# Five modulation blocks instead of eight on VectorE, row sums of y in four parts, y sent out by three engines

**Profiler page.** How to read it: one execution, slowest core, us unless ns; L and a number is a source line. 1 busy time by engine, 2 the same in 40 slices (tenths; PEclk the granted TensorE clock), 3 DMA queues, 4 the chain that set the end, 5 groups by cost and what they waited for, 6 DMA issues and landing times.

```text
span 991.2 us, 23553 instructions; the slowest of 8 cores (979.6 to 991.2 us)
## 1 busy us (share of the span) xinstructions
PE 859.6 (87%) x10690; PEld 506.7 (51%) x10690; DVE 318.8 (32%) x587; ACT 153.5 (15%) x306; POOL 31.7 (3%) x51
## 2 busy tenths in 40 slices
PE   1966689999988889976899899999998998988985
PEld 0423357778777634533456576545444444444443
DVE  0173233777776447888611300000000000000001
ACT  1211124412221152104010110010000000000000
POOL 1200000000000210100000000000000000000000
PEclk9977889999999899987789999999999999999998
DMA  8999998999999799999689999999999999999993
GB/s 269 326 327 330 319 314 265 298 293 299 294 303 291 242 313 301 315 342 314 216 261 324 317 319 329 325 326 335 324 335 326 334 322 339 322 336 325 330 331 121
DMA packets 88021, 303.72 MB, mean 306 GB/s; under 512 B 10054, under 2 KB 14115, under 8 KB 87922
## 3 DMA queue, kind: packets, MB, share of 16 engines
q1 hardware_dynamic: 86114, 297.97, 93.0%
q0 software_dynamic: 1520, 4.02, 1.4%
q10 hardware_dynamic: 288, 0.23, 0.1%
HBM read 300.31 MB, written 1.93 MB: 305 GB/s over the span
## 4 chain that ended last, share of the span: by engine, by line
PE 49%; DMA 35%; DVE 9%; ACT 3%; issue 3%; SPq 1%; DVEq 0%; ACTq 0%
DMA RW<-in_weights 35%; PE PB L1382 13%; PE PB L1386 6%; PE PB L1463 6%; DVE AV L961 5%; PE PB L1464 5%; PE PB L1465 5%; PE PB L1321 4%; PE PB L1473 2%; PE PB L1438 1%; DVE XP L1008 1%; PE PB L1504 1%; ACT AB L648 1%; PE PB L1701 1%; SPq L541 0%
## 5 line engine op out<-in xcount | busy, mean ns | idle before, releaser
L1382 PE MATMUL PB<-RW,H 128*32 128x256 f32 x2816 | 186.8, 382 | 19.5 <-DMA RW<-in_weights 15.5
L961 DVE SCALAR_TENSOR_TENSOR AV<-RW,CS,AV 128x512 f32<-128x512 f32 x240 | 162.1, 744 | 7.3 <-DMA RW<-in_weights 7.2
L1154 DVE TENSOR_SCALAR FS<-PB 128x256 f32<-128x256 f32 x19 | 8.1, 425 | 404.2 <-PE PB L1386 404.2
L1382 PEld LDWEIGHTS PB<-RW,H 128*32 128x32 f32 x2816 | 83.1, 109 | 95.2 <-DMA RW<-in_weights 53.0
L1386 PE MATMUL PB<-RW,H 128*32 128x256 f32 x1408 | 108.8, 379 | 0.0
L1382 PE MATMUL PB<-RW,ACTV 128*32 128x256 f32 x1408 | 93.6, 383 | 13.6 <-DMA RW<-in_weights 13.2
L1463 PE MATMUL PB<-WH,HH 128*128 128x388 f32 (+1 forms) x272 | 97.4, 358 | 0.0
L1464 PE MATMUL PB<-WH,HL 128*128 128x388 f32 (+1 forms) x272 | 93.5, 344 | 0.0
L1465 PE MATMUL PB<-WX,HH 128*128 128x388 f32 (+1 forms) x272 | 93.3, 343 | 0.0
L1321 PE MATMUL PB<-RW,CS 128*32 128x512 f32 x512 | 76.2, 665 | 8.6 <-DMA RW<-in_weights 8.6
L1382 PEld LDWEIGHTS PB<-RW,ACTV 128*32 128x32 f32 x1408 | 38.1, 109 | 61.2 <-DMA RW<-in_weights 45.3
(11 more groups left out here) (267 smaller groups left out, 715.6 us busy)
## 6 DMA issues: line engine op xcount, KB each, us to landing
RW<-in_weights SPq DMA_DIRECT2D x520, 512.0 KB, 14.7
RW<-in_weights SPq DMA_DIRECT2D x32, 388.0 KB, 10.0
RW<-in_weights SPq DMA_DIRECT2D x16, 384.0 KB, 7.5
XP<-in_x_t SPq DMA_DIRECT2D x4, 896.0 KB, 13.7
G<-in_b_g SPq DMA_DIRECT2D x4, 256.0 KB
XO<-in_x_own_t SPq DMA_DIRECT2D x1, 664.0 KB, 5.8
SS<-in_gla_state POOLq DMA_DIRECT2D x1, 512.0 KB, 6.6
XTK<-in_x_own POOLq DMA_DIRECT2D x2, 256.0 KB, 8.6
```

Source lines behind the costliest of these rows:

```text
L961: d.scalar_tensor_tensor(out=acc[q][:, :], in0=w, scalar=c, in1=acc[q][:, :], op0=ALU.mult, op1=ALU.add).then_inc(S["ada_acc"], 1)
L1382: e.matmul(out[ZONE * z:ZONE * z + ZONE, 0:HALF], own_rows(b, k, z % 2), RW[n % RAW][:, c:c + HALF], start=(k == 0), stop=(k == total - 1) ...
```

**Timings so far.**

| | before |
|---|---|
| device time, 3 runs | median 994.14 us (992.81 to 1028.42) |
| the profiled execution | 993.13 us, span 991.2 us on the slowest core (cores 979.6 to 991.2) |
| TensorE (PE) busy | 859.6 us, 87% |
| VectorE (DVE) busy | 318.8 us, 32% |
| ScalarE (ACT) busy | 153.5 us, 15% |
| bytes moved | 303.72 MB, mean 306 GB/s |
| chain that ended last | PE 49%, DMA 35%, DVE 9%, ACT 3%, issue 3%, SPq 1% |
| line with most time of that chain | DMA RW<-in_weights 35% |

**Reference program.**

```
mod = silu(c) @ w_ada + b_ada              # 2048 x 12288, for 2 vectors c a core
sh1, sc1, g1, sh2, sc2, g2 = split(mod, 6)
h   = rmsnorm(x, g_mix) * (1 + sc1) + sh1
z   = h @ w_in                             # q, k, v, pool input u, gq, gk, gv, gg, ga
mix = concat(window attention, pooling mixer, gated linear attention)
x   = x + g1 * (mix @ w_out)
h2  = rmsnorm(x, g_ffn) * (1 + sc2) + sh2
gate, up = split(h2 @ w_gu, 2)             # 2048 x 11264
x   = x + g2 * ((silu(gate) * up) @ w_down)
y   = rmsnorm(x, g_final)
```

**Patch.**

`ON_DVE` shrinks from eight blocks (`sc2.*`, `sh2.*`) to five (`sc2.*`, `sh2.0`); `sh2.1` to `sh2.3` go to TensorE. The order of the stream is written out by fixed counts in place of the balance of columns. VectorE takes its modulation panels at the end of each turn, two places ahead, where it took them at the start, four places ahead. The sums of squares for the last norm are added up once for each quarter of the columns, in the bank that the modulation has left. `y` leaves by 2 DMAs each of SyncE, ScalarE and GpSimd, where SyncE issued 8.

```diff
--- before.py
+++ after.py
@@ -64,7 +64,7 @@
 MODS = ("sh1", "sc1", "g1", "sh2", "sc2", "g2")
 ADA = [f"{m}.{n}" for n in range(4) for m in ("sc1", "sh1")]
 ADA += [f"{m}.{n}" for m in ("g1", "sc2", "sh2", "g2") for n in range(4)]
-ON_DVE = [b for b in ADA if b[:3] in ("sc2", "sh2")]
+ON_DVE = [b for b in ADA if b[:3] == "sc2"] + ["sh2.0"]
 ON_PE = [b for b in ADA if b not in ON_DVE]
 WIDE = ("wide0", "wide1", "wide2", "wide3")
 ALL_TILES = {"kvu0": 2} | {b: 5 for b in WIDE}
@@ -157,30 +157,26 @@
         if group >= 0 and at in places:
             out.append(("wide0", 4 // PK * group + places.index(at)))
 
-    steps = [sum(step_columns(s) for s in STEPS.get(n, ())) for n in range(len(OWN) + 1)]
-    work = [(x, 0) for x in whole("kvu0", "kvu1", *WIDE[1:])]
-    work += [(x, steps[n] + steps[n + 1]) for n, x in enumerate(OWN[:N_IN])]
     by_pe, by_dve = whole(*[b for b in ADA[N_FIRST:] if b in ON_PE]), whole(*ON_DVE)
     late = by_pe[-COVER:]
     by_pe = by_pe[:-COVER]
-    array = sum(array_columns(b) + more for (b, _), more in work) + sum(array_columns(b) for b, _ in by_pe)
-    rows = sum(row_columns(b) for (b, _), _ in work) + sum(row_columns(b) for b, _ in by_pe + by_dve)
-    a = r = 0
-    turn = 0
-    for x, more in work:
+    out += whole("kvu0", "kvu1")
+    out[-15:-15] = by_pe[:2]
+    del by_pe[:2]
+    for n, x in enumerate(whole(*WIDE[1:])):
         out.append(x)
-        a += array_columns(x[0]) + more
-        r += row_columns(x[0])
-        while (by_pe or by_dve) and r * array < a * rows:
-
-            turn += 1
-            from_dve = by_dve and "kvu" not in x[0] and (turn % 2 or not by_pe)
-            ada = by_dve if from_dve else by_pe
-            for y in ada[:2]:
-                out.append(y)
-                a += array_columns(y[0])
-                r += row_columns(y[0])
-            del ada[:2]
+        out += by_dve[:1 + (n % 4 == 3)]
+        del by_dve[:1 + (n % 4 == 3)]
+        if n % 3:
+            out += by_pe[:2]
+            del by_pe[:2]
+    for n, x in enumerate(OWN[:N_IN]):
+        out.append(x)
+        out += by_dve[:1]
+        del by_dve[:1]
+        if n % 4 or n < 8:
+            out += by_pe[:2]
+            del by_pe[:2]
     out += by_dve + by_pe + OWN[N_IN:] + late
     for f in range(N_GU):
         out += whole(f"gate{f}", f"up{f}")
@@ -260,12 +256,14 @@
 beside(OUT_END + COVER, "rms2", "h2a", "h2b", "h2c", "h2d")
 for _k in range(4):
     beside(AT["gate4", 2 * _k], f"gf{_k}")
+for _k in range(3):
+    beside(AT[f"down{_k + 1}", 4], f"ss3_{_k}")
 for _f in range(N_GU):
     beside(AT[f"gate{_f + 1}", 3] if _f + 1 < N_GU else AT["down0", 3], f"at{_f}")
 
-beside(N_PANELS - 1, "ss3")
-
-SIDE = [s for n in sorted(SIDE_AT) for s in SIDE_AT[n] if s not in NO_PE and not s.startswith("ss2")]
+beside(N_PANELS - 1, "ss3_3")
+
+SIDE = [s for n in sorted(SIDE_AT) for s in SIDE_AT[n] if s not in NO_PE and s[:3] not in ("ss2", "ss3")]
 SIDE_N = {s: n for n, s in enumerate(SIDE)}
 
 
@@ -293,7 +291,7 @@
 GTE, GTE_N = offsets([("later", P), ("all", P), ("upto", ROWS_N), ("after", ROWS_N), ("whole", 3), ("causal", ROWS_N),
                       ("valid", N_PRIOR)])
 BAND, BAND_N = offsets([("own", 4 * ROWS_N), ("state", 4 * ROWS_N), ("sinks", HEADS)])
-RAW, HIS, LOS, AHEAD = 12, 3, 3, 4
+RAW, HIS, LOS, AHEAD, ADA_AHEAD = 12, 3, 3, 4, 2
 WIDE_PANELS = [n for n, (b, _) in enumerate(PANELS) if b in WIDE]
 
 MODF_KINDS = ("sc1", "sh1", "sc2", "sh2")
@@ -452,8 +450,8 @@
         "gate_abs gate_exp gate_ln log_gate k_prior exp_own q_dec k_dec k_last o_gain "
         "o_sq o_rms o_recip o_scaled mixed "
 
-        "x1 x1_sq ss2_mm rstd2 h2_normed h2 x2 x2_sq ss3 rms3 rstd3 x2_gain x2_gain_last y_act y_dve "
-        "outs_pool outs_state outs_kv y_out").split()
+        "x1 x1_sq ss2_mm rstd2 h2_normed h2 x2 x2_sq ss3_mm rms3 rstd3 x2_gain x2_gain_last y_act y_dve "
+        "outs_pool outs_state outs_kv y_out y_pool").split()
     S = {n: ctx.enter_context(nc.semaphore(n)) for n in names}
     x_in = [ctx.enter_context(nc.semaphore(f"x_in{i}")) for i in range(5)]
     raw = [ctx.enter_context(nc.semaphore(f"raw{i}")) for i in range(RAW)]
@@ -524,7 +522,7 @@
         return S[e], v
 
     def added(x):
-        return S["mod_added"], sum(not b.startswith("g") for b in ADA[:x + 1])
+        return S["mod_added"], sum(s.startswith("turn") for s in SIDE[:SIDE_N[f"turn{x}"] + 1])
 
     def side_of_ada(x):
         return f"spread{x}" if ADA[x].startswith("g") else f"turn{x}"
@@ -533,6 +531,11 @@
     NORM_AT = KT // 2
     H_AT = {LAST[ADA[2 * g + 1]] + 1: g for g in range(4)}
 
+
+    def y_out(e, parts, sem):
+
+        for sbuf, dram in fold_parts(XN, outs["y"])[parts]:
+            e.dma_start(dram, sbuf).then_inc(S[sem], 16)
 
     @block.sync
     def _(sp):
@@ -560,12 +563,11 @@
                 panel_done(sp, n - RAW)
             w = columns_of(n)
             sp.dma_start(RW[n % RAW][:, 0:w], ins["weights"][n][:, 0:w]).then_inc(raw[n % RAW], 16)
-        y_parts = fold_parts(XN, outs["y"])
-        for sem, v, x, n in (("y_act", 1, 0, slice(0, 2)), ("y_dve", 1, 0, slice(2, 4)), ("y_dve", 2, 2, slice(0, 4))):
-            sp.wait_ge(S[sem], v)
-            for sbuf, dram in y_parts[x:x + 2 + x]:
-                sp.dma_start(dram[:, n, :], sbuf[:, n, :]).then_inc(S["y_out"], 16)
-        sp.wait_ge(S["y_out"], 16 * 8)
+        sp.wait_ge(S["y_act"], 1)
+        sp.wait_ge(S["y_dve"], 1)
+        y_out(sp, slice(0, 2), "y_out")
+        sp.wait_ge(S["y_out"], 16 * 4)
+        sp.wait_ge(S["y_pool"], 16 * 2)
 
 
     @block.gpsimd
@@ -630,6 +632,8 @@
         for n in range(3):
             g.wait_ge(S["x2"], n + 1)
             g.tensor_tensor(XN[:, n, :], X1[:, n, :], GFN[:, n, :], ALU.mult).then_inc(S["x2_gain"], 1)
+        g.wait_ge(S["y_dve"], 2)
+        y_out(g, slice(4, 6), "y_pool")
 
 
     @block.scalar
@@ -916,13 +920,15 @@
                     side[step]()
             if n in H_AT:
                 h_parts(H_AT[n])
-        side_done(a, "ss3")
-        a.activation(STF[:, 60:62], bank("ss3")[:, 0:2], ACT.Sqrt, bias=cst("eps"), scale=1.0 / D).then_inc(S["side_act"], 1)
+        a.wait_ge(S["ss3_mm"], 4)
+        a.activation(STF[:, 60:62], PB[:, ADA_BANK, 0:2], ACT.Sqrt, bias=cst("eps"), scale=1.0 / D).then_inc(S["rms3"], 1)
 
         a.wait_ge(S["rstd3"], 1)
         a.wait_ge(S["x2_gain"], 3)
         a.wait_ge(S["x2_gain_last"], 1)
         copy(XN[:, 0:2, 0:HALF], XN[:, 0:2, 0:HALF], "y_act", scale=STF[:, 62:63])
+        a.wait_ge(S["y_dve"], 2)
+        y_out(a, slice(2, 4), "y_out")
 
 
     @block.vector
@@ -1205,7 +1211,7 @@
             if x == 0:
                 d.wait_ge(S["rstd2"], 1)
                 d.wait_ge(*side_sem("x1T3"))
-                d.wait_ge(*added(ADA.index("sh2.3")))
+                d.wait_ge(S["mod_added"], 16)
             for s, y in slots(H2[:, x, :]):
                 r = (RS2[:, 0:OWN_P], RS2[:, OWN_P:OWN_P + ZONE])[s]
                 d.tensor_tensor(y, y, r.unsqueeze(1).broadcast_to([P, 4, y.shape[2]]), ALU.mult).then_inc(S["h2_normed"], 1)
@@ -1265,7 +1271,6 @@
         for n, (b, i) in enumerate(PANELS):
             if n + AHEAD < N_PANELS:
                 lo(n + AHEAD)
-                ada_panel(n + AHEAD)
             if n == NORM_AT:
                 d.wait_ge(*acc_sem("ss", 1))
                 d.reciprocal(RS[:, :], RS[:, :]).then_inc(S["rstd1"], 1)
@@ -1288,10 +1293,12 @@
                     side[step]()
             if n in H_AT:
                 h_rows(H_AT[n])
+            if n + ADA_AHEAD < N_PANELS:
+                ada_panel(n + ADA_AHEAD)
         d.wait_ge(*side_sem("gf3"))
         d.wait_ge(S["x2"], 4)
         d.tensor_tensor(XN[:, 3, :], X1[:, 3, :], GFN[:, 3, :], ALU.mult).then_inc(S["x2_gain_last"], 1)
-        d.wait_ge(*side_sem("ss3"))
+        d.wait_ge(S["rms3"], 1)
         d.reciprocal(STF[:, 62:64], STF[:, 60:62]).then_inc(S["rstd3"], 1)
 
         d.wait_ge(S["rstd3"], 1)
@@ -1507,15 +1514,17 @@
                 mm = e.matmul(out[zone, HALF:FOLD], few, row[:, c:c + QUARTER], start=True, stop=True, skip_group_check=True)
             return mm
 
-        def row_sums():
-            out = bank("ss3")
-            e.wait_ge(S["same_made"], 3)
-            e.wait_ge(S["x2_sq"], 4)
-            for n in range(4):
-                for s, at in ((0, 56), (1, 52)):
-                    mm = e.matmul(out[:, s:s + 1], SAME[:, s, :], STF[:, at + n:at + n + 1], start=(n == 0 and s == 0),
-                                  stop=(n == 3), skip_group_check=True)
-            done(mm)
+        def row_sums(n):
+
+            out = PB[:, ADA_BANK, :]
+            if n == 0:
+                e.wait_ge(S["same_made"], 3)
+                e.wait_ge(S["ada_rows"], len(ON_PE))
+            e.wait_ge(S["x2_sq"], n + 1)
+            for s, at in ((0, 56), (1, 52)):
+                mm = e.matmul(out[:, s:s + 1], SAME[:, s, :], STF[:, at + n:at + n + 1], start=(n == 0 and s == 0),
```

(7 more changed lines are left out.)

**Outcome.** New time over old: 1.0084, so slower.

| | before | after |
|---|---|---|
| device time, median of 7 runs | 993.63 us (990.29 to 1028.42) | 1003.5 us (993.74 to 1006.09) |
| after / before | | 1.0084, 95% interval 1.0057 to 1.0111 |
| the profiled execution | 993.13 us, span 991.2 us, core 2 | 998.14 us, span 996.3 us, core 3 |
| median span of the 8 cores | 985.7 us | 988.3 us |
| DVE busy | 318.8 us (32%) | 258.3 us (26%) |

A forecast was written before the change was run, and what follows sets the result against it. The prediction took TensorE to set the pace in the wide blocks, VectorE between 450 and 500 us, and the weights later. 994 - 14.8 + 5 - 3 = 981 us, put at 982 for the new order; range 971 to 993.

The forecast's parts named there:

- the 1 us for the new order: Over the turns: losses from the new fixed order raise the summed 981 us to the forecast 982 us.
- The 14.8 us: From 450 to 550 us: time the weights' stream would win back at 328 GB/s with VectorE relieved of 24 panels.
- the 5 us: Time given back for TensorE's 14.3 us of new work, most of which was to fit where TensorE waits.
- The wide stage: Wide blocks: TensorE sets the pace, 48 us busy of 50; the order stays almost as dense, so little change expected.
- TensorE's added work: Three modulation blocks moved to TensorE: 4.8 us a block, 14.3 us more work, mostly hidden where TensorE waits.
- The end: Kernel end: row sums shrink from 1.9 to about 0.5 us, issuing y by some 2 us; 3 us together.
- The strongest counter-case: Wide to own turns: TensorE ends last, all 14.3 us on the path, ring buffers held longer (6 us): 997 us.
- half fed: Between 450 and 500 us: TensorE, short of weights while VectorE sets the pace, is granted clocks of 0.80 and 0.63.

**Why the prediction was wrong.**

**What the prediction said.** Between 450 and 500 us VectorE, loaded with modulation panels, set the pace; 61 us taken off it would give back up to 14.8 us that the weights' stream lost from 450 to 550 us; TensorE's 14.3 us of new work would cost 5 of these; the end would give 3; and 1 us was added for what the turns lose in the new fixed order: 982 us. Measured: 1003.5 us beside 993.63, and 0.36% slower on a second chip.

**The step that failed** is the last term, the 1 us for the new order. The order is written out in the diff, and the prediction counted it only for the wide blocks, not for the turns on the core's own rows. The first block of these turns, `gq`, held 12 panels of 512 KB and now holds 32; 32 x 0.524 MB are 16.8 MB, which at the 328 GB/s of the later stage need 51 us, and `gq` took 50.3 us in the median of the cores where it had taken 19.9. From 360 to 400 us on core 3 TensorE was busy 13.8 and 13.6 us of 20, at a granted clock of 0.84 and 0.71, where before the change it had 17.3 and 19.9 us at 1.00. The work that it hadn't done then it had to do later, 40 us busy of 40 from 420 to 460 us, and the stream, which until then had run full, fell to 291 and 233 GB/s between 440 and 480 us. The stage from the first to the last own panel grew from 151.7 to 162.4 us; with the old balanced order in the changed kernel it took 147.5 us. So in place of 1 us the order cost some 15, as far as stages measured on two chips can be set side by side.

**The main cause, shown.** The fixed order of the stream packs the modulation panels where TensorE has least else to do, and so turns a gain into a loss. With nothing changed but the places of the modulation panels within this stage (18, 26, 24 and 16 in the four blocks of turns, in place of 32, 22, 20 and 10) the kernel ran at 0.9922 of the kernel before (interval 0.9856 to 0.9988) and the stage in 141 to 150 us. With the old balanced order put back and the rest of the change kept it ran at 0.9873 (0.9793 to 0.9954). The changed kernel ran at 1.0084 and, on another chip, at 1.0036. With the three blocks moved and nothing else changed the kernel ran at 0.9916 (0.9886 to 0.9946).

**The 14.8 us and the 5 us.** Together they are a gain of 9.8 us, and with the three blocks moved alone, in the old balanced order, the gain was 8.5 us (997.38 to 988.85 us). So the sum of the two was sized well. The reading behind the 14.8 us was not. The stream's gaps from 450 to 550 us were all put down to VectorE, but the deepest lie in these two windows of the kernel before (core 2, us and busy us of TensorE, weight loads, VectorE, ScalarE and GpSimd, then TensorE's clock, DMA share, GB/s):

```profile
490.00:500.00 10.00, 10.00 (x64) 4.96 (x64) 4.21 (x7) 0.00 (x0) 0.00 (x0) 0.50 0.45 154
500.00:510.00 10.00, 10.00 (x120) 5.01 (x121) 1.75 (x4) 2.46 (x7) 0.58 (x1) 0.72 0.72 218
```

VectorE is busy 6 us of 20 here, TensorE all of them, at a clock of 0.50 and 0.72. By the same sum these 20 us hold 5.3 + 3.4 = 8.7 of the 14.8 us. That the total came out near is in part luck. How the 8.5 us are shared between VectorE's relief and TensorE's clock no run separates.

**The wide stage** was said to stay "almost as dense", so that little was expected of it. The counts bear it out: 86 panels in the three wide blocks before and after. But VectorE's new place, two panels ahead and behind its steps, made SyncE wait longer for its ring buffers. With the old place put back in the changed kernel the own turns began at 332 to 335 us, where a kernel with the new place and the same panels up to there began them at 336 to 339 us on the same chip. The prediction named this only for its worst case, with 6 us. It shows with 4 us at the start of the own turns; that kernel ran at 0.9963 of the one before (0.9917 to 1.0010), and how much reaches the end stays open. In the old balanced order the late place did no visible harm (0.9873 with it, 0.9916 in the kernel with the early place).

**TensorE's added work** was put at 14.3 us, of which 5 would show. Its line grew by 11.1 us of busy time. With 64 of 512 columns left in the three blocks, the own turns began 4 us earlier and the stage kept its 159 to 169 us, `gq` its 52.6. The kernel with the three blocks moved alone carries all of this work and is faster than the one before. It is not the cause.

**The end** was put at 3 us: it gave 2.1 to 3.7 us on cores 0 to 5 (from VectorE's first operation on the last `down` sum to the end of the span, 13.2 and 10.9 us on core 3). Of these 2.3 us, 1.3 are the row sums (1.92 to 0.61 us). The issue of y fell from 5.5 us to 2, but from the end of its last scaling to the end of the span it is 7.1 us before (984.12 to 991.2, core 2) and 6.3 after (990.04 to 996.3, core 3): only 0.8 us shorter. GpSimd's issue, which the prediction took for a slower one, was not: 1.18 us for its two stores, beside 1.28 on SyncE and 1.95 on ScalarE. The Trainium skill (DMA: Bandwidth & Descriptors, Issuing engines are not separate DMA queues) says that DMAs started from several engines run on the same 16 DMA engines and save only the issuing time; the trace agrees in that no more than the issuing time came back, 0.8 us at the end for 3.5 us less of issue (with 6 stores in place of 8).

**The strongest counter-case** of the prediction, 997 us, had TensorE end last "in every turn", with all its new matmuls on the path. It was closer in time than the forecast, but by luck: in the first third of the own stage it was the weights that ended last, because of the order, and the new matmuls were not what cost the time.

**What to carry to other kernels.**

When a diff writes out an order, count it before anything else: for each stage, the bytes that it loads and the matmuls that it runs, each as time at the rates that the trace shows. A ring of 12 buffers can even out some 19 us here, by an estimate (12 x 0.524 MB at 328 GB/s) that no run tested; the `gq` turns asked for 30 us more of the stream than before (19.9 to 50.3 us), and the sums over the whole kernel don't show it. Work that is light for the engine and heavy for the stream (here a panel of 512 KB for 0.6 us of TensorE) belongs beside the steps that are heavy for the engine: 36 panels in the block with the most steps went at 323 GB/s, in the fastest kernel measured. And relief of one engine is worth only what the next one in line leaves of it.

**What the runs showed of the hardware.**

TensorE's granted clock can halve in a stretch that the profile shows as busy throughout, on some cores and not on others that run the same work. After the change, core 3 against core 5 (windows in the same columns as above), core 3 first:

```profile
490.00:500.00 10.00, 10.00 (x104) 5.81 (x98) 0.69 (x1) 0.46 (x2) 0.00 (x0) 0.86 0.85 345
500.00:510.00 10.00, 10.00 (x68) 4.62 (x64) 1.74 (x4) 0.00 (x0) 0.11 (x1) 0.50 0.32 104
```

```profile
490.00:500.00 10.00, 10.00 (x116) 5.91 (x118) 2.43 (x5) 0.00 (x0) 0.07 (x1) 1.00 0.86 283
500.00:510.00 10.00, 10.00 (x168) 5.69 (x164) 0.88 (x2) 2.54 (x8) 0.52 (x1) 1.00 0.85 271
```

A clock of 0.50 is the lower of the two levels, 1.2 GHz, and 1.00 is 2.4. What stood ahead of the fall are the matmuls of attention's values, small ones of 64 columns (timeline of core 3):

```profile
496.79 0.34 PE L1633 MATMUL PB<-KVU,PT 68*68 68x64 f32 x2
497.05 0.19 PEld L1629 LDWEIGHTS PB<-KVU,PT 128*64 128x64 f32 x2
...
498.75 0.49 PE L1633 MATMUL PB<-KVU,PT 68*68 68x64 f32 x2
```

Two matmuls of this kind take 0.34 us at 496.79 and 0.49 us at 498.75. In the 10 us at 0.50 core 3 ran 68 matmuls where core 5 ran 168. The kernel before has it too, from 480 to 500 us on core 3 (0.50 and 0.50) and not on core 5 (1.00 and 1.00), whose span was 5.6 us shorter. So part of the spread between cores, and of which core ends last, is probably made here in both kernels; I made no run to take it away alone. It doesn't explain the loss, since core 5, at 1.00 between 480 and 510 us in both, also went from 982.2 to 987.9 us. But the order moves it: between 430 and 520 us a window of 10 us with TensorE busy for over 9.7 us and a clock under 0.8 is found on seven of the eight cores before, on three after, and on none with the modulation panels spread over the turns. The prediction took the low clock of 475 to 500 us for that of a TensorE "half fed"; it was busy 22.33 us of 25 there.
